# Hybrid decoder layer on 8 cores: one load and store of u per chunk, two history buffers, GpSimd's matrices placed later, u's weights in column panels behind x

## What was changed

Channels of u are stored in turned order (16 by 8 instead of 8 by 16 within a panel of 128), so a chunk of u is one DMA of long rows and so is a chunk of z; the weights and biases that see this order are permuted on the host. History has two buffers and its loads are asked for two chunks ahead. The matrices of the next chunk stand later in GpSimd's order (`AHEAD`). The u weights lie by column panel, not by rows, six of their eight loads wait for x pieces, and TensorE begins P0 with two panels instead of five. The sample group's u stores are issued by SyncE, and P1's in another order among the x loads. The Toeplitz copies are spread over four positions.

```diff
+AHEAD = [2, 2, 2, 2, 2, 4, 5]
...
-    po, po_s, hist = rb([8, 8, 2]), rb([256]), rb([256])
+    po, po_s, hist = rb([8, 8, 2]), rb([256]), [rb([256]), hist1]
...
-    w_u = place(late, [16, 1024], BF16)
+    w_u = place(late, [8, 16, 128], BF16)
...
-        dst = bass.AP(uscr.tensor, mc * 128 * 2176 + s0 * 272 + c0, [[2176, 128], [272, ns], [1, nc_]])
+        dst = bass.AP(uscr.tensor, mc * 128 * 2176 + s0 * 16 * 2176 + c0, [[272, 128], [16 * 2176, ns], [1, nc_]])
...
-                if G == 'P0' and kc % 2 == 0:
-                    E.wait_ge(wul[kc // 2].s, wul[kc // 2].at(kc // 2))
                 if kc % 2 == 0:
                     E.wait_ge(act.s, act.at('xg', G, kc))
                 else:
                     E.wait_ge(dve.s, dve.at('xg', G, kc))
                 for mc in mcs:
                     if kc == 0:
+                        if G == 'P0':
+                            E.wait_ge(wul[mc].s, wul[mc].at(mc))
                         bs[mc] = bk.claim(E, 'u', G, mc)
-                    i = E.matmul(bank(bs[mc])[:, 0:512], w_u[:, kc, mc * 128:(mc + 1) * 128], xnT[:, kc, c0:c0 + 512], start=kc == 0, stop=kc == 15)
+                    i = E.matmul(bank(bs[mc])[:, 0:512], w_u[:, mc, kc, :], xnT[:, kc, c0:c0 + 512], start=kc == 0, stop=kc == 15)
...
-        u_outer('P0', range(5))
-        ones('P0')
-        for mc in (5, 6, 7):
+        u_outer('P0', range(2))
+        for mc in range(2, 8):
+            E.wait_ge(wul[mc].s, wul[mc].at(mc))
             u_tile('P0', mc)
+            if mc == 3:
+                ones('P0')
...
-            u_out(E, G, mc)
+            if G != 'S':
+                u_out(E, G, mc)
...
-        piece('P1', 0)
         root('P0')
-        for i in range(1, 8):
+        for i in range(8):
             piece('P1', i)
...
+        for mc in range(4):
+            u_evac('P0', mc)
         for i in range(2):
             piece('P1', i)
-        inverse('P0')
-        for mc in range(5):
-            u_evac('P0', mc)
+        u_evac('P0', 4)
...
+            if k >= 2:
+                p = PIECE['P0', min(7, 2 * k - 1)]
+                E.wait_ge(xld[p].s, xld[p].at('P0', p))
+            E.dma_start(out=w_u[:, k].rearrange("p a b -> p (a b)"), in_=I['wu'][k]).then_inc(wul[k].s, wul[k].tick(k, by=16))
...
-                p = 0.0 if ch == 0 else BASE[ch - 1] + 5 / 3
+                p = 0.0 if ch == 0 else BASE[ch - 1] + 1 + AHEAD[ch - 1]
...
-                p = 0.0 if ch == 0 else BASE[ch - 1] + 10 / 3
+                p = 0.0 if ch == 0 else BASE[ch - 1] + 3 + AHEAD[ch - 1]
...
-        for mc in range(3):
-            x_in('M1', mc)
+        x_in('M1', 0)
+        for mc in range(5):
+            u_out(E, 'P1', mc)
+        for i in (1, 2):
+            x_in('M1', i)
+        for mc in range(5, 8):
+            u_out(E, 'P1', mc)
         for mc in range(8):
-            u_out(E, 'P1', mc)
+            u_out(E, 'S', mc)
...
-                for s_ in range(8):
-                    src = bass.AP(uscr.tensor, ch * 128 * 2176 + s_ * 272, [[2176, 16], [16 * 2176, 8], [1, 272]])
-                    E.dma_start(out=U[s_ * 16:(s_ + 1) * 16], in_=src).then_inc(uld.s, uld.tick(ch, by=16))
+                E.dma_start(out=U.rearrange("p g c -> p (g c)"), in_=uscr[ch]).then_inc(uld.s, uld.tick(ch, by=16))
...
+                    if s_ in (2, 4, 6):
+                        yield BASE[ch] + 0.2 + s_ / 6
...
-                    dst = bass.AP(zscr.tensor, ch * 128 * 1152 + s_ * 144, [[1152, 16], [16 * 1152, 8], [1, 144]])
-                    E.dma_start(out=dst, in_=zgs[s_ * 16:(s_ + 1) * 16]).then_inc(zw.s, zw.tick(by=16))
+                E.dma_start(out=zscr[ch], in_=zgs.rearrange("p g c -> p (g c)")).then_inc(zw.s, zw.tick(by=16))
...
-                        zv = zscr[c].rearrange("p (s c) -> p s c", s=8, c=144)
-                        E.dma_start(out=zg[:, c, 0:1024].rearrange("p (s c) -> p s c", s=8, c=128), in_=zv[:, :, 0:128]).then_inc(zr.s, zr.tick(by=16))
-                        E.dma_start(out=zg[:, c, 1024:1152].rearrange("p (s c) -> p s c", s=8, c=16), in_=zv[:, :, 128:144]).then_inc(zr.s, zr.tick(by=16))
+                        for t0, z0, n in ((0, 0, 128), (1024, 128, 16)):
+                            src = bass.AP(zscr.tensor, c * 128 * 1152 + z0, [[144, 128], [16 * 1152, 8], [1, n]])
+                            E.dma_start(out=zg[:, c, t0:t0 + 8 * n].rearrange("p (s c) -> p s c", s=8, c=n), in_=src).then_inc(zr.s, zr.tick(by=16))
...
+        def history(c):
+            E.dma_start(out=hist[c % 2], in_=I['hist'][PC[c]]).then_inc(hil[c % 2].s, hil[c % 2].tick(c, by=16))
+
         def pooling():
+            yield -0.1
+            E.wait_ge(act.s, act.at('ue', 'M1', 7))
+            for k in range(NU):
+                E.wait_ge(uw[k].s, uw[k].at('end'))
+            history(0)
+            history(1)
             for c in range(8):
-                yield U_POOL + c - (0.1 if c == 0 else -0.1)
-                if c == 0:
-                    E.wait_ge(act.s, act.at('ue', 'M1', 7))
-                    for k in range(NU):
-                        E.wait_ge(uw[k].s, uw[k].at('end'))
-                else:
-                    E.wait_ge(act.s, act.at('hist', c - 1))
-                E.dma_start(out=hist, in_=I['hist'][PC[c]]).then_inc(hil.s, hil.tick(c, by=16))
                 yield U_POOL + c + 1.05
+                if c < 6:
+                    E.wait_ge(act.s, act.at('hist', c))
+                    history(c + 2)
                 E.wait_ge(act.s, act.at('po_s', c))
                 E.dma_start(out=O['pool_s'][PC[c]], in_=po_s).then_inc(psw.s, psw.tick(c, by=16))
...
+    turned = np.arange(1024).reshape(8, 8, 16).transpose(0, 2, 1).reshape(1024)
     shared = {
-        'wu': f(w_in[:, 1024:2048].reshape(8, 2, 128, 1024).transpose(0, 2, 1, 3).reshape(8, 128, 2048)),
+        'wu': f(_panels(w_in[:, 1024 + turned])),
```

More of the change, by code:

```diff
@@ L195, in emit @@
     hraw = [rc([16]) for _ in range(2)]
+    hist1 = rc([256])
     xnT = place(4 * KB, [16, NX], BF16)
@@ L302, in emit @@
     zw, zr = count('z_out'), count('z_in')
-    hil, psw, pow_ = count('hist'), count('pools'), count('poolp')
+    hil, psw, pow_ = [count('hist%d' % k) for k in range(2)], count('pools'), count('poolp')
     kvw = [count('kvw%d' % k) for k in range(2)]
@@ L393, in u_tile @@
             b = bk.claim(E, 'u', G, mc)
-            run(b, n, lambda kc: w_u[:, kc, mc * 128:(mc + 1) * 128], lambda kc: xnT[:, kc, c0:c0 + n], 16, 'u', G, mc)
+            run(b, n, lambda kc: w_u[:, mc, kc, :], lambda kc: xnT[:, kc, c0:c0 + n], 16, 'u', G, mc)
         def u_outer(G, mcs):
@@ L417, in u_first @@
                 E.wait_ge(dve.s, dve.at('xn', G, kc))
-                i = E.matmul(bank(b)[:, 0:n], w_u[:, kc, 0:128], xnT[:, kc, c0:c0 + n], start=kc == 0, stop=kc == 15)
+                i = E.matmul(bank(b)[:, 0:n], w_u[:, 0, kc, :], xnT[:, kc, c0:c0 + n], start=kc == 0, stop=kc == 15)
             i.then_inc(pe.s, pe.tick('u', G, 0))
@@ L968, in act_prog @@
                 side.to(U_POOL + c + (ti + 1) / 3)
-            E.wait_ge(hil.s, hil.at(c))
-            cp(up[:, :, 130:178].rearrange("p s (i k) -> p s i k", i=16, k=3)[:, :, :, 0:2], hist.rearrange("p (s i k) -> p s i k", s=8, i=16, k=2), 'hist', c)
+            E.wait_ge(hil[c % 2].s, hil[c % 2].at(c))
+            cp(up[:, :, 130:178].rearrange("p s (i k) -> p s i k", i=16, k=3)[:, :, :, 0:2], hist[c % 2].rearrange("p (s i k) -> p s i k", s=8, i=16, k=2), 'hist', c)
             E.wait_ge(pe.s, pe.at('pool', c, 1024))
@@ L1191, in dve_prog @@
             pr.to(1 + i // 2)
+        inverse('P0')
+        for mc in range(4):
+            u_evac('P0', mc)
         for i in range(2):
             piece('P1', i)
-        inverse('P0')
-        for mc in range(5):
-            u_evac('P0', mc)
+        u_evac('P0', 4)
         for i in range(2, 4):
@@ L1560, in pool_prog @@
         for k in range(8):
-            E.dma_start(out=w_u[:, 2 * k:2 * k + 2, :].rearrange("p a b -> p (a b)"), in_=I['wu'][k]).then_inc(wul[k].s, wul[k].tick(k, by=16))
+            if k >= 2:
+                p = PIECE['P0', min(7, 2 * k - 1)]
+                E.wait_ge(xld[p].s, xld[p].at('P0', p))
+            E.dma_start(out=w_u[:, k].rearrange("p a b -> p (a b)"), in_=I['wu'][k]).then_inc(wul[k].s, wul[k].tick(k, by=16))
         pr_, pi_ = [PP[:, 0, k, :] for k in range(9)], [PP[:, 1, k, :] for k in range(9)]
@@ L1931, in make_in_maps @@
     dsk = np.concatenate([dsk.reshape(8, 32, 64), np.zeros((8, 96, 64), np.float32)], axis=1)
+    turned = np.arange(1024).reshape(8, 8, 16).transpose(0, 2, 1).reshape(1024)
     shared = {
-        'wu': f(w_in[:, 1024:2048].reshape(8, 2, 128, 1024).transpose(0, 2, 1, 3).reshape(8, 128, 2048)),
+        'wu': f(_panels(w_in[:, 1024 + turned])),
         'wq': f(_panels(w_in[:, 2048:3072])), 'wp': f(_panels(w_in[:, 0:1024])), 'wg': f(_panels(w_in[:, 3072:9216])),
```

(6 more changed lines are left out.)

## The program it belongs to

```python
xn = rmsnorm(x, norm1_g)
z = xn @ w_in                      # [pool 1024 | ssm 1024 | q 1024 | 3 gates x 2048]
y_pool, pool_new = pool_mixer(u_pool, pool_prev, ...)   # trailing windows over u_pool and 15 rows of history
bbr, bbi = zoh(dt, A, B)           # per group: 64 complex states, 16 inputs
h = associative_scan(A_bar, B_bar @ u_group)
y = C_re @ h_re - C_im @ h_im + D * u
zg = gelu(y);  zg = zg * sigmoid(zg @ glu_w + glu_b);  y_ssm = zg @ ssm_proj
y_xa = cross_attention(q, memory)
merged = sigmoid(g0) * y_pool + sigmoid(g1) * y_ssm + sigmoid(g2) * y_xa
x = x + merged @ w_out
x = x + relu(rmsnorm(x) @ mlp_w1) ** 2 @ mlp_w2
```

## The kernel as it stood

| | before |
|---|---|
| three timed runs | 2447.31 us median, 2443.16 to 2639.89 |
| profiled execution, its own time | 2439.98 us |
| its span, slowest core | 2438.4 us (cores 2420.2 to 2438.4) |
| TensorE busy | 2173.9 us, 89% |
| VectorE / ScalarE / GpSimd busy | 934.9 / 526.8 / 460.0 us |
| TensorE busy, 1500 to 2440 us | 920.20 of 940 us |
| DMA packets, under 512 B | 134986, 69392 |
| loads of u: issues, KB each, median us to landing | 64, 68.0, 5.3 |
| stores of z: issues, KB each, median us to landing | 64, 36.0, 4.3 |
| loads of history: issues, KB each, median us to landing | 8, 128.0, 5.9 |

### One profiled run, no edit

One profiled execution on the slowest core, in us unless ns is written; L12 is line 12 of the kernel. 1 busy time (PEld: TensorE's weight loads), 2 busy tenths in 40 slices (PEclk: granted clock), 3 DMA queues, 4 the chain that ended last, 5 costly groups with the idle time before them and its releaser, 6 DMA issues.

```text
span 2438.4 us, 38644 instructions; the slowest of 8 cores (2420.2 to 2438.4 us)
## 1 busy us (share of the span) xinstructions
PE 2173.9 (89%) x13963; PEld 1169.2 (48%) x14194; DVE 934.9 (38%) x1622; ACT 526.8 (22%) x1097; POOL 460.0 (19%) x721
## 2 busy tenths in 40 slices
PE   5777677796877787999999999999999999999997
PEld 2434444453443443555555545555555555555567
DVE  4856663526444262532223432222222222222257
ACT  4332223121223311121113321000110011001245
POOL 5327342325343032000000000000000000000100
PEclk9889888898888898999999999999999999999999
DMA  9648674665635015368334434433444333444513
GB/s 243 146 95 142 118 148 88 111 121 87 108 74 98 9 31 109 57 113 225 61 70 70 69 61 70 70 66 66 69 70 70 67 65 68 70 70 70 96 50 133
DMA packets 134986, 220.85 MB, mean 91 GB/s; under 512 B 69392, under 2 KB 88080, under 8 KB 134288
## 3 DMA queue, kind: packets, MB, share of 16 engines
q0 software_dynamic: 43488, 157.86, 37.7%
q1 hardware_dynamic: 74544, 58.14, 8.8%
q10 hardware_dynamic: 16768, 2.36, 0.6%
HBM read 354.96 MB, written 20.02 MB: 154 GB/s over the span
## 4 chain that ended last, share of the span: by engine, by line
PE 75%; DVE 11%; DMA 5%; issue 4%; SPq 2%; POOL 1%; ACT 1%; ACTq 1%; DVEq 0%; POOLq 0%
PE ps L381 71%; DVE arena L1070 7%; DMA arena<-xP 2%; DVE arena L1078 1%; DVE arena L1260 1%; POOL arena L1536 1%; DMA arena<-hist 1%; ACT arena L743 1%; DMA arena<-wb 1%; DVE arena L1090 1%; ACTq L369 1%; SPq L1811 1%; DMA arena<-wq 1%; PE ps L535 1%; SPq L1794 0%
## 5 line engine op out<-in xcount | busy, mean ns | idle before, releaser
L381 PE MATMUL ps<-arena 128*128 128x512 bf16 (+3 forms) x11999 | 2000.5, 327 | 167.1 <-DVE arena L1070 92.6
L381 PEld LDWEIGHTS ps<-arena 128*128 128x128 bf16 (+1 forms) x12226 | 1048.3, 100 | 1091.2 <-issue 221.9
L743 ACT ACTIVATE arena<-arena 128x512 bf16<-128x512 f32 (+5 forms) x514 | 257.2, 536 | 996.9 <-DVE arena L1078 866.7
L1070 DVE TENSOR_TENSOR arena<-arena 128x512 f32<-128x512 f32 (+12 forms) x516 | 320.7, 637 | 140.1 <-ACT arena L743 50.3
L1536 POOL TENSOR_TENSOR arena<-arena 128x64 f32<-128x64 f32 (+5 forms) x354 | 273.0, 778 | 382.2 <-ACT arena L747 122.1
L1078 DVE SCALAR_TENSOR_TENSOR arena<-ps,arena 128x512 f32<-128x512 f32 (+1 forms) x240 | 133.4, 558 | 447.3 <-PE ps L381 434.2
L743 ACT ACTIVATE arena<-ps,arena 128x512 f32<-128x512 f32 (+4 forms) x253 | 137.9, 559 | 595.6 <-PE ps L381 485.9
L1070 DVE TENSOR_TENSOR arena<-arena,ps 128x512 f32<-128x512 f32 (+2 forms) x216 | 110.6, 513 | 340.8 <-PE ps L381 339.7
L1078 DVE SCALAR_TENSOR_TENSOR arena<-arena,ps 128x512 f32<-128x512 f32 (+2 forms) x144 | 79.7, 553 | 406.1 <-PE ps L381 352.4
L1527 POOL DMA_DIRECT2D arena<-w x120 | 63.6, 530 | 879.0 <-PE ps L381 869.2
L1078 DVE SCALAR_TENSOR_TENSOR arena<-arena 128x512 bf16<-128x512 f32 (+3 forms) x152 | 100.2, 700 | 25.7 <-ACT arena L743 18.8
(11 more groups left out here) (61 smaller groups left out, 462.4 us busy)
## 6 DMA issues: line engine op xcount, KB each, us to landing
arena<-w POOLq DMA_DIRECT2D x128, 512.0 KB, 5.0
arena<-wg POOLq DMA_DIRECT2D x48, 512.0 KB, 6.6
arena<-xM SPq DMA_DIRECT2D x32, 512.0 KB, 8.3
arena<-wb POOLq DMA_DIRECT2D x24, 512.0 KB, 7.3
arena<-xP SPq DMA_DIRECT2D x16, 512.0 KB, 28.8
arena<-wq POOLq DMA_DIRECT2D x16, 512.0 KB, 7.8
arena<-ck POOLq DMA_DIRECT2D x16, 512.0 KB, 7.1
arena<-cv POOLq DMA_DIRECT2D x16, 512.0 KB, 7.2
```

What stands on the lines that cost most here:

```text
L381: i = E.matmul(bank(b)[:, 0:n], lhs(kc), rhs(kc), start=kc == 0, stop=kc == kcs - 1)
L743: E.activation(out, in_, func, **kw).then_inc(act.s, act.tick(*key))
L1070: E.tensor_tensor(out, a, b, op).then_inc(dve.s, dve.tick(*key))
```

## A guess before measuring

TensorE waiting for data in the first 1000 us was taken as what the change acts on, the last 1400 us being untouched dense matmul. 8 + 4 + 10 + 18 = 40 us from 2447.31 us gave 2407 us, range 2370 to 2442.

## Timing with the edit

The edit saved 4.7% of the run time.

The changed kernel takes 2326.8 to 2332.6 us, the kernel before 2443.2 to 2447.3 us; the ratio is 0.953, 95% interval 0.949 to 0.957. That is faster by 4.7%, and outside the range that was forecast.

The account below looks back on a forecast made before the run.

Parts of the forecast that it names:

- x and u's first weights come sooner: At the start: holding six of eight u weight pieces behind x brings the first group's x sooner, counted as 8 us.
- the sample stores leaving ScalarE: At the start: moving the sample stores off ScalarE saves 4 us, half of its 8.68 us issue stall.
- chunk 0's hand-over: History 0 takes 20.57 us among u loads; loading ahead, one long-row u load and two buffers should give 10 us.
- later arithmetic recovers 18 us: Between 200 and 1000 us: later GpSimd arithmetic recovers 18 us of TensorE's 24.9 and 24.7 us branch and q weight waits.
- the rest is DMA load: Between 200 and 1000 us: branch and q weight waits beyond the 18 us recovered were put down to DMA load.
- nothing of the 60.2 us behind VectorE goes: Between 200 and 1000 us: no gain counted from 60.2 us of waits behind VectorE, since scans and normalisations remain.
- fewer gaps raise the granted clock: Fewer gaps may lift the granted clock, 0.85 around chunk 0's hand-over; this only widened the range downward.
- late matrices might reach TensorE too late: GpSimd's later matrices miss TensorE in five or more chunks; with some 10 us lost at the start, 2465 us.

## Afterwards

### Why the prediction was wrong

**The main cause of the outcome is the place of GpSimd's arithmetic in its order of instructions.** GpSimd computes the SSM matrices of the next chunk between the weight loads that it issues, and the change puts this arithmetic later in that order. With this edit alone the kernel before went from 2438.9 to 2391.0 us; with only this edit undone, the changed kernel went from about 2330 to 2418.8 us. From the beginning of chunk 2 to that of chunk 7 the change saved 65.5 us, and the late place alone saved 60.5 us of the same stretch.

How it works: in the kernel before, GpSimd reached that arithmetic early, stood there (81.85 us at chunk 7) for ScalarE, then computed with the next loads interleaved, and TensorE waited 24.9 us for branch weights and 24.7 us for q weights. With the late place alone those waits are 1.8 and 1.4 us. From chunk 2 to chunk 7 the late place took 44 us of waits for weights, 10 us of waits for ScalarE and 11 us of TensorE's own busy time, which fell as the granted clock of the stretch rose from 0.899 to 0.946. Both the wait ahead of the loads and the arithmetic behind it do harm: with the arithmetic of chunks 1 to 7 replaced by tiny settings, the place was still worth 28 us in this stretch, against 65 us with the arithmetic. The Trainium skill, DMA: Bandwidth & Descriptors, section "Anatomy of one DMA — SWDGE (gpsimd) path", says that a DMA engine never waits on a semaphore and that the issuing sequencer does; the trace agrees, as the wb panel that TensorE needed was issued only at 923.55 us, behind two waits of GpSimd.

**That x and u's first weights come sooner and give 8 us, and the sample stores leaving ScalarE 4 us:** the sum came out, its parts were not shown. TensorE reached chunk 0 12 us earlier (184.5 against 196.5 us, median of the cores). With the whole start put back alone it reached chunk 0 at 192 us, so 7.5 of the 12 us are the start's, and the kernel took 2339.4 us, 9 us more. Nothing separated x from the sample stores.

**That chunk 0's hand-over gives 10 us:** the mechanism was right, the size was short. The two intervals from chunk 0 to chunk 2 fell by 24.5 us. With history again asked for after use alone the kernel took about 2348 us (18 us more), with eight loads and stores a chunk alone 2351.2 us (21 us more). The prediction read one wait of 20.57 us, on the slowest core of one execution, and halved it; in the first two intervals ScalarE waited for history between 7 and 31 us, depending on the core. It did not see that the loads of chunks 1 and 5 were due to come under the same pressure once the other waits went: with short rows put back, TensorE waited 28.6 us for u there.

**That later arithmetic recovers 18 us of the 49.6 us of waits for wb and wq, "the rest is DMA load":** this is the step that failed. With the late place alone, and all the short rows still there, 3.2 of the 49.6 us were left, so nearly none of it was DMA load. The panels that TensorE waited for landed 5 to 12 us after their issue, against medians of 7.3 and 7.8 us over the whole run; they were issued late. The prediction used none of GpSimd's own rows, neither its wait of 81.85 us nor the times at which it issued the loads. The stretch from chunk 2 to chunk 7 gained 65.5 us, more than the waits for weights, because waits for ScalarE fell as well (27.1 to 16.7 us) and TensorE was busy for 11.5 us less with the same work at a higher clock.

**That nothing of the 60.2 us behind VectorE goes:** right for the later chunks, wrong for the first two. From chunk 2 to chunk 7 TensorE waited 34.3 us for VectorE before and 36.2 us after. From chunk 0 to chunk 2 it was 40.8 us before and 31.6 after, and 44.0 us with the history loads put back: these waits belong to the hand-over, as VectorE was itself waiting for ScalarE there (49.7 us before, 30.3 after, on the slowest cores), and ScalarE for history.

**That fewer gaps raise the granted clock:** right, but it was given no term in the sum. The clock over the whole span rose from 0.953 to 0.972 (mean of the two dies' medians). From chunk 0 to chunk 7 TensorE's waits fell by 72 us and its busy time by 19 us, together the 90 us of these intervals.

**That late matrices might reach TensorE too late:** the place did cost time where it stood alone, by another way. The first two intervals were then 15.5 us longer: weight loads that the arithmetic had kept apart went out together, the history load of chunk 0 took 30.24 us instead of 20.57, and ScalarE waited 53 us for history in these intervals, against 11 before (medians of the cores). With history asked for ahead and the long rows, the same place gained 13 us in interval 0-1 (105 to 92) and 3 us in the next. With the tiny settings in place of the arithmetic it lost 18.5 us there even so; why stays open.

The single removals cost 89, 21, 18 and 9 us, 137 us together (by the ratios 159), for a gain of about 110 us: the edits are not additive. The late place gave its 60 to 65 us from chunk 2 on with or without the other edits; in the first two intervals it lost 15.5 us without them and gained 16 us with them.

### What to carry to other kernels

When one engine both computes and issues loads, read its own timeline, not only the waits of the engine that starves: look for a long wait followed by arithmetic with loads behind it, and move the arithmetic behind the loads that it would hold up. A wait "for a DMA" is no evidence of DMA load until the time of issue has been looked at. Loads set free in this way can crowd another one: here the history load had to be asked for ahead as well. Cut the traces at fixed points of the program before adding up waits; here the intervals showed two edits that depend on each other and a place effect of 28 us that the total gave as 10 us.

### What the runs showed of the hardware

VectorE's time for the same instruction depended on GpSimd's arithmetic, and only for some operands. VectorE's groups between 250 and 950 us (busy us, mean ns), in the changed kernel:

```profile
L1075 DVE TENSOR_TENSOR arena<-arena 128x512 f32<-128x512 f32 x56 | 50.8, 927 | 4.4
L1266 DVE TENSOR_TENSOR_SCAN arena<-arena 128x512 f32<-128x512 f32 x28 | 41.2, 1472 | 2.9
L1075 DVE TENSOR_TENSOR arena<-ps,arena 128x512 f32<-128x512 f32 x56 | 36.0, 684 | 22.9 <-PE ps L486 21.4 <-DVE arena L1075 0.2
L1075 DVE TENSOR_TENSOR arena<-arena 128x4 f32<-128x4 f32 x98 | 24.2, 270 | 5.8
```

and with almost no arithmetic on GpSimd, at the old place:

```profile
L1076 DVE TENSOR_TENSOR arena<-arena 128x512 f32<-128x512 f32 x56 | 37.5, 690 | 4.4
L1076 DVE TENSOR_TENSOR arena<-ps,arena 128x512 f32<-128x512 f32 x56 | 36.0, 684 | 23.1 <-PE ps L487 21.6 <-DVE arena L1076 0.2
L1267 DVE TENSOR_TENSOR_SCAN arena<-arena 128x512 f32<-128x512 f32 x28 | 34.3, 1225 | 2.9
...
L1076 DVE TENSOR_TENSOR arena<-arena 128x4 f32<-128x4 f32 x98 | 13.4, 161 | 5.8
```

The instruction with both inputs in SBUF went from 927 to 690 ns and the scan from 1472 to 1225 ns; the same operation with one input in PSUM took 684 ns with and without. At one place, the old one, the changed kernel's means were 811, 1465 and 683 ns with the arithmetic. The four-column instruction had a mean of 564 ns in the kernel before, 270 ns in the changed kernel and 161 ns without the arithmetic. With the late place alone it fell from 564 to 246 ns while the instruction of 512 columns rose from 810 to 885 ns, so the place also decided which of VectorE's instructions met GpSimd's. The Trainium skill, SBUF — State Buffer, section "SBUF: two separate sides", says that the two engines share a pair of ports by an exclusive lock, and that a VectorE instruction with two SBUF inputs takes part in it against a GpSimd instruction that reads SBUF. The trace agrees in that the instruction with a PSUM input did not change (684 ns). At the late place all of this cost about 10 us in the end: 2326.8 to 2332.6 us with the arithmetic, 2319.0 us without. From chunk 2 to chunk 7 it was 26.5 us, and TensorE's waits for VectorE there were 36.2 and 17.3 us; the first two intervals gave part of it back.
